# Hybrid block with a mixture of experts: half of the shared expert behind the routed ones, first token rows found ahead of their gates, experts dealt to bodies by router group

### What does this kernel compute?

```python
scores = jax.nn.sigmoid((t @ w_router).astype(jnp.float32))
sel_scores = scores + router_bias.astype(jnp.float32)
grp_score = lax.top_k(sel_scores.reshape(T, N_GROUPS, per_group), 2)[0].sum(-1)
_, g_idx = lax.top_k(grp_score, TOPK_GROUPS)            # 4 of 8 groups
...
_, e_idx = lax.top_k(jnp.where(e_mask, sel_scores, -jnp.inf), TOP_K)   # 8 of 64 experts
w = jnp.take_along_axis(scores, e_idx, axis=1)
w = w / jnp.sum(w, axis=-1, keepdims=True) * ROUTED_SCALE
gates = jnp.zeros((T, N_EXPERTS), jnp.float32).at[jnp.arange(T)[:, None], e_idx].set(w)

def expert(acc, xs):
    wg, wu, wd, g = xs                                   # 1024x256, 1024x256, 256x1024
    h = jax.nn.silu(t @ wg) * (t @ wu)
    return acc + g[:, None] * (h @ wd), None

routed, _ = lax.scan(expert, jnp.zeros_like(t), (w_e_gate, w_e_up, w_e_down, gates.T))
shared = (jax.nn.silu(t @ w_s_gate) * (t @ w_s_up)) @ w_s_down
h = layer_norm(ALPHA * h + routed + shared, ln2_g[l], ln2_b[l])
```

### Which lines change?

- The shared expert runs ahead of the loop for tiles 0 and 1 only (AHEAD). For tiles 2 and 3 it runs behind the last body, from acc transposed anew, with its weights loaded a second time into freed slots.
- The token indices of the first three rounds come from three columns of meta alone (first_slots, first_indices, first_gather), ahead of the gates' columns, which VectorE now computes later; the first body's order is written out.
- A body takes experts b, b + 8, ..., b + 56, so one of each router group (expert, in_places). A token has four groups, so at most four of its experts are in the last body, and rows 0 to 3 of its eight are loaded and added during the last body (early_rows, add_rows). Rows 4 and 5 are loaded alone, 6 and 7 as a pair.
- Tiles 0 and 1 are summed by VectorE alone, the last pair of tiles 2 and 3 by identity products on top of the shared expert's down products.

Its core, with plain renamings left out:

```diff
--- before.py
+++ after.py
...
+        PAIR_AT = {(0, 0): 28672, (0, 2): 38144, (1, 0): 0, (1, 2): 2048,
+                   (2, 0): 28672, (2, 2): 38144, (3, 0): 6144, (3, 2): 6144 + 2048,
+                   (0, 6): 12288 + 2048, (1, 6): 12288 + 4096, (2, 6): 18432, (3, 6): 18432 + 2048}
+        ROW_AT = {(0, 4): 4096, (1, 4): 4096 + 1024, (2, 4): 38144 + 2048, (3, 4): 0,
+                  (0, 5): 6144 + 4096, (1, 5): 6144 + 5120, (2, 5): 12288, (3, 5): 12288 + 1024}
+        ws_gu_2 = at(22528, 2, KD, DE)
+        ws_dn_2 = at(22528 + 4096, 2, DM)
+        hT_2 = at(42240, 2, KD, P)
...
             unit(f"rl{t}", "rl_a", t + 1)
         hidden_units(NT - 1)
         unit(f"rl{NT - 1}", "rl_a", NT)
-        for t in range(NT):
+        for t in range(AHEAD):
             unit(f"sg{t}", "sh_h", t + 1)
-        for t in range(NT):
+        for t in range(AHEAD):
             unit(f"st{t}", "sh_t", t + 1)
+        for t in range(AHEAD):
             unit(f"sd{t}0", "sh_y", 2 * t + 1)
             unit(f"sd{t}1", "sh_y", 2 * t + 2)
 
 
 
-        PE_PAIRS = ((2, 3), (2, 3), (2,), (2,))
-        TAIL_BANKS = ((0, 1), (2, 3), (4, 7), (5, 6))
+        TAIL_BANKS = {2: (4, 7), 3: (2, 3)}
+        FIRST = 400
         number = {u[0]: n for n, u in enumerate(units)}
 
         def made(name):
...
+            def followers(n, last):
+
+                b0 = sp.snap(n % BODIES)
+                ids = [sp.snap(expert(b0, 4 + r)) for r in range(3)]
+                if last:
+                    return ids + [None] * 5
+                b1 = sp.snap((n + 1) % BODIES)
+                ids += [b1] + [sp.snap(expert(b1, r)) for r in range(1, 3)]
+                return ids + [sp.snap(expert(b1, 4 * q + 3)) for q in range(2)]
...
+            def early_rows(i0, n):
+
+
+                written = sp.snap(n * 32)
+                for b in range(XBUF):
+                    sp.wait_ge(Y_ST[b], written)
+                load_rows(0, 0)
+                sp.dma_start(ws_gu_2[:, 0], w_s_gate[0].rearrange("(p k) f -> p k f", k=KD)).then_inc(S["ld_sgu"], 16)
+                sp.dma_start(ws_gu_2[:, 1], w_s_up[0].rearrange("(p k) f -> p k f", k=KD)).then_inc(S["ld_sgu"], 16)
+                sp.wait_ge(S["xt_m"], i0 + 5)
+                load_rows(0, 2)
+                sp.wait_ge(S["gu_m"], 4 * i0 + 16)
+                load_rows(1, 0)
+                load_rows(1, 2)
 
...
+                    if last and r == 3:
+                        early_rows(i0, n)
                     if r and not (last and r > 3):
                         sp.wait_ge(S["dn_m"], 4 * i0 + 4 * r)
-                        reload(n, r - 1, load_down, last)
+                        reload(ids, r - 1, load_down)
...
+            sp.dma_start(ws_dn_2, w_s_down[0].rearrange("(p k) n -> p k n", k=2)).then_inc(S["ld_sdn"], 16)
+            sp.wait_ge(S["early_v"], 1)
+            load_rows(2, 0)
+            sp.wait_ge(S["early_v"], 2)
+            load_rows(2, 2)
+            sp.wait_ge(S["gu_m"], 4 * i_end + 20)
+            load_rows(3, 0)
+            load_rows(3, 2)
+
+            one_more = sp.snap(n_end * 32 + 16)
+            sp.wait_ge(Y_ST[1], one_more)
+            sp.wait_ge(Y_ST[2], one_more)
+            sp.dma_start(ln2_g, ln2_g_in[0:1, :].broadcast_to([P, DM])).then_inc(S["ld_ln2"], 16)
+            sp.dma_start(ln2_b, ln2_b_in[0:1, :].broadcast_to([P, DM])).then_inc(S["ld_ln2"], 16)
 
             stored = sp.snap(n_end * 32 + 32)
             sp.wait_ge(Y_ST[0], stored)
+            load_rows(2, 4)
+            sp.wait_ge(S["early_v"], 3)
+            load_rows(3, 4)
+            sp.wait_ge(S["dn_m"], 4 * i_end + 16)
+            load_rows(0, 4)
+            load_rows(1, 4)
+
+            sp.wait_ge(S["dn_m"], 4 * i_end + 20)
             sp.wait_ge(Y_ST[1], stored)
-            load_pair(0, 2)
+            load_rows(0, 5)
+            load_rows(1, 5)
+            sp.wait_ge(S["gu_m"], 4 * i_end + 24)
+            load_rows(2, 5)
+            load_rows(3, 5)
 
             sp.wait_ge(S["dn_m"], 4 * i_end + 24)
-            load_pair(1, 2)
             sp.wait_ge(Y_ST[2], stored)
-            for t, j in ((0, 3), (1, 3), (2, 3), (2, 2), (3, 2), (3, 3)):
-                load_pair(t, j)
+            for t in range(NT):
+                load_rows(t, 6)
...
+            def first_gather(i):
+                pool.wait_ge(S["pre_v"], i + 1)
+                pool.sem_inc(S["turn_p"], 1)
+                pool.indirect_dma_start(out=xg[:, i, :], out_offset=None, in_=h_rows,
+                                        in_offset=bass.IndirectOffsetOnAxis(ap=idx_p[:, i:i + 1], axis=0),
+                                        bounds_check=last_token, oob_is_err=False).then_inc(X_GA[i], 16)
...
+            def late_rows(t, banks):
+                act.wait_ge(S["late_m"], t - 1)
+                for half in range(2):
+                    copy(hT_2[:, t - 2, 4 * half:4 * half + 4], ps[:, banks[half], :].rearrange("p (k c) -> p k c", c=P))\
+                        .then_inc(S["late_a"], 1)
+            late_rows(2, (0, 1))
+            late_rows(3, (2, 7))
+            for t in (2, 3):
+                act.wait_ge(S["late_m"], t + 1)
+                a.activation(silu_g[:, t - 2], ps[:, t + 1, 0:DE], ACT.Silu).then_inc(S["sh_si"], 1)
+            for t in (2, 3):
+                act.wait_ge(S["late_m"], t + 3)
+                copy(heT[:, t - 2], ps[:, t, 0:DE]).then_inc(S["sh_t"], 1)
...
-            v.tensor_tensor(R[4], R[4], R[5], ALU.add).then_inc(S["ro_sel"], 1)
+            v.tensor_tensor(in_places(chosen), by_group(R[4]), by_group(R[5]), ALU.add).then_inc(S["ro_sel"], 1)
             dve.wait_ge(S["ro_sel"], 1)
             shared_h(0)
 
-            link(v.tensor_tensor(R[5], R[0], R[4], ALU.mult))
+            link(v.tensor_tensor(in_places(R[5]), by_group(R[0]), in_places(chosen), ALU.mult))
             link(v.tensor_reduce(s5[:], R[5], AX.X, ALU.add))
             link(v.reciprocal(s5[:], s5[:]))
             link(v.tensor_tensor(R[5], R[5], per_tile(s5[:]), ALU.mult))
 
             link(v.tensor_scalar(R[5], R[5], ROUTED_SCALE, None, ALU.mult))
-            link(v.tensor_copy(column(6), R[5]))
-            link(v.tensor_tensor_scan(flat(R[6]), keep[:, 0:NT * NE], flat(R[4]), 0.0, ALU.mult, ALU.add))
-            link(v.tensor_scalar(column(5), R[6], -1.0, None, ALU.add))
-            link(v.tensor_tensor(R[5], R[5], column(6), ALU.subtract))
-            link(v.tensor_copy(column(7), R[5]))
-            link(v.tensor_tensor(column(8), R[5], column(7), ALU.subtract))
             shared_h(1)
             dve.wait_ge(S["pos_m"], 1)
             link(v.scalar_tensor_tensor(R[6], ps[:, 7, 0:NT * NE].rearrange("p (t e) -> p t e", e=NE), 1.0,
-                                        R[4], ALU.add, ALU.mult))
-            for c in range(MAXC):
-                ins = v.tensor_scalar(pos_x[:, c * NE:(c + 1) * NE, :].rearrange("p e t -> p t e"), R[6],
-                                      -1.0 - CAP * c, None, ALU.add)
-            link(ins)
+                                        chosen, ALU.add, ALU.mult))
+
+            def positions(c):
+                return v.tensor_scalar(pos_x[:, c * NE:(c + 1) * NE, :].rearrange("p e t -> p t e"), R[6],
+                                       -1.0 - CAP * c, None, ALU.add)
+
+            link(positions(0))
...
+                if first:
+                    hidden(0, 0, 0, True)
+                    indices(1, 1)
+                    placed(3, 3, 0)
+                    indices(2, 2)
+                    placed(4, 4, 0)
+                    indices(3, 3)
+                    placed(5, 5, 0)
+                    hidden(1, 1, 0, True)
+                    indices(4, 4)
+                    y_half(0, 0, 0)
+                for r in range(2 if first else 0, ROUNDS):
+                    y_half(i0 + (r - 1), (r + 5) % ROUNDS, n if r else n - 1)
+                    if last and r == 3:
+                        for key in ((0, 0), (0, 2), (1, 0)):
+                            add_rows(*key)
+                        for key in ((1, 2), (2, 0)):
+                            add_rows(*key)
+                    if last and r == 5:
+                        add_rows(2, 2)
+            def add_rows(t, k):
+                dve.wait_ge(S[f"y_ld{t}{k}"], 16)
+                o = y_in[2, 0][:, 0] if (t, k) in ((2, 0), (2, 2)) else acc[:, t]
+                for j in range(2 if (t, k) in PAIR_AT else 1):
+                    if (t, k, j) == (2, 0, 0):
+                        continue
+                    if (t, k, j) == (3, 0, 0):
+                        dve.wait_ge(S["late_m"], 2)
+                        ins = v.scalar_tensor_tensor(o, o, ALPHA, y_in[t, k][:, j], ALU.mult, ALU.add)
+                    elif k == 6 and j == 1:
+                        ins = v.tensor_tensor_reduce(o, o, y_in[t, k][:, j], 1.0, 0.0, ALU.add, ALU.add,
+                                                     accum_out=sums[:, t, 0:1])
+                    else:
```

(214 more changed lines are left out.)

135 lines of the change are left out of this document (44 added, 91 removed), and 4 rows, old and new, of the table PAIR_AT.

### What does the profiler show before the change?

How to read it: one execution, slowest core, us unless ns; L and a number is a source line. 1 busy time by engine, 2 the same in 40 slices (tenths; PEclk the granted TensorE clock), 3 DMA queues, 4 the chain that set the end, 5 groups by cost and what they waited for, 6 DMA issues and landing times.

```text
span 1035.9 us, 17341 instructions
## 1 busy us (share of the span) xinstructions
PE 961.9 (93%) x6754; PEld 428.5 (41%) x6754; DVE 367.5 (35%) x946; ACT 233.0 (22%) x465; POOL 133.8 (13%) x152
## 2 busy tenths in 40 slices
PE   6999897989999999999999999998999998999953
PEld 3444376765456543333333333333333332343221
DVE  1057899234364841211222111211121221121367
ACT  1224611254242102211112111111111121121102
POOL 3000411110000020211111111111111111111000
PEclk9999899898999999999999999998999998999977
DMA  8014123025102846999999999999999999998892
GB/s 288 1 40 163 40 82 122 1 81 204 52 1 99 347 156 219 370 407 403 415 407 400 421 379 413 387 391 406 360 381 406 359 392 392 366 395 329 320 395 97
DMA packets 59801, 282.01 MB, mean 272 GB/s; under 512 B 9808, under 2 KB 20304, under 8 KB 32752
## 3 DMA queue, kind: packets, MB, share of 16 engines
q1 hardware_dynamic: 45648, 247.76, 60.4%
q0 software_dynamic: 14112, 33.68, 8.5%
HBM read 268.82 MB, written 29.36 MB: 288 GB/s over the span
## 4 chain that ended last, share of the span: by engine, by line
PE 70%; DMA 15%; DVE 11%; ACT 2%; issue 1%; SPq 1%; DVEq 0%; POOLq 0%; ACTq 0%
PE ps L1616 26%; DMA arena<-in_w_e_up 12%; PE ps L1639 12%; PE ps L1487 5%; PE ps L1320 5%; PE ps L1604 3%; DVE arena L946 3%; PE ps L1548 3%; DVE top L944 3%; PE ps L1405 2%; PE ps L1696 2%; PE ps L1541 1%; DMA arena<-in_w_in 1%; PE ps L1457 1%; PE ps L1477 1%
## 5 line engine op out<-in xcount | busy, mean ns | idle before, releaser
L1616 PE MATMUL ps<-arena 128*32 128x512 f32 x3072 | 346.4, 603 | 14.5 <-DMA arena<-in_w_e_up 14.5
L629 ACT ACTIVATE arena<-ps 128x512 f32<-128x512 f32 (+6 forms) x255 | 137.2, 575 | 314.6 <-PE ps L1639 148.7
L1616 PEld LDWEIGHTS ps<-arena 128*32 128x32 f32 x3072 | 95.9, 111 | 223.3 <-issue 206.9
L1639 PE MATMUL ps<-arena 128*32 128x512 f32 x1536 | 173.6, 592 | 0.6 <-ACT arena L629 0.6
L1209 DVE SCALAR_TENSOR_TENSOR arena<-ps,slot_v,arena 128x256 f32<-128x256 f32 x48 | 23.2, 484 | 316.0 <-ACT arena L830 316.0
L599 POOL DMA_INDIRECT y_rows<-arena,idx_s x48 | 48.4, 1009 | 475.5 <-DVE arena L1216 464.5
L1639 PEld LDWEIGHTS ps<-arena 128*32 128x32 f32 x1536 | 49.7, 110 | 115.3 <-issue 114.4
L830 ACT ACTIVATE arena<-ps 128x256 f32<-128x256 f32 x48 | 18.5, 385 | 316.4 <-PE ps L1616 316.4
L1320 PE MATMUL ps<-arena 128*128 128x512 f32 x176 | 81.7, 622 | 7.6 <-ACT arena L698 4.0
L1216 DVE COPY arena<-ps 128x512 f32<-128x512 f32 x48 | 33.2, 692 | 123.6 <-PE ps L1639 123.6
L1604 PEld LDWEIGHTS ps<-ident,arena 128*128 128x128 f32 x384 | 46.5, 194 | 41.5 <-issue 39.9
(11 more groups left out here) (244 smaller groups left out, 742.2 us busy)
## 6 DMA issues: line engine op xcount, KB each, us to landing
arena<-in_w_e_gate SPq DMA_DIRECT2D x64, 1024.0 KB, 9.9
arena<-in_w_e_up SPq DMA_DIRECT2D x64, 1024.0 KB, 21.3
arena<-in_w_e_down SPq DMA_DIRECT2D x64, 1024.0 KB, 20.9
arena<-y_rows SPq DMA_DIRECT2D x16, 1024.0 KB, 11.7
arena<-in_w_in SPq DMA_DIRECT2D x8, 1024.0 KB, 5.2
arena<-in_w_out SPq DMA_DIRECT2D x2, 2048.0 KB, 9.5
arena<-in_x SPq DMA_DIRECT2D x4, 512.0 KB, 5.4
arena<-in_x SPq DMA_DIRECT2D x1, 2048.0 KB, 8.2
```

Source lines behind the costliest of these rows:

```text
L629: return a.activation(o, i, ACT.Copy)
L1616: last = m(ps[c * QUAD:(c + 1) * QUAD, 2 + i2(r), :], xgT[:, i2(r), k * P + c * QUAD:k * P + (c + 1) * QUAD], w[:, :, k], start=k == 0, st ...
L1639: last = m(ps[c * QUAD:(c + 1) * QUAD, 5 + half, :], heT_x[:, i2(r), k * P + c * QUAD:k * P + (c + 1) * QUAD], w[:, k, half * 512:(half + ...
```

### What were the times without the change?

| what | us |
|---|---|
| median of 3 runs (lowest, highest) | 1033.74 (1033.12, 1035.05) |
| the profiled execution's own time, and its span | 1037.7, 1035.9 |
| TensorE (PE) busy in the span | 961.9 (93%) |
| VectorE (DVE), ScalarE (ACT), GpSimd (POOL) busy | 367.5, 233.0, 133.8 |
| from 440 to 600 us: TensorE busy, DMA share | 160.0 of 160, 1.00 |
| DMA traffic | 282.01 MB, mean 272 GB/s |
| chain of waits: PE, DMA, DVE | 70%, 15%, 11% |

### What did the forecast say?

TensorE was taken to limit the stretch ahead of the loop, TensorE and DMA the loop, and a serial chain of scatter, row loads, identity products and VectorE work the tail: 1034 - 16 - 13 + 3 = 1008 us, between 996 and 1022.

### Faster or slower?

The edit hardly moved the run time (-0.29%).

The changed kernel took 1031.48 us (median of 20, 1027.71 to 1033.65) against 1033.51 us (20 runs, 1029.86 to 1036.22): ratio 0.9971, 95% interval 0.9960 to 0.9982, so 3 us faster (0.29%; the two medians lie 2.0 us apart), where 26 us were forecast. The profiled execution took 1032.75 us, its span is 1031.0 us.

The account below looks back on a forecast made before the run.

Parts of the forecast that it names:

- The front: Ahead of the expert loop: shared-expert products removed, first routed product earlier by 17 us, less 1 us: 16 us gained.
- the added row transposition: Ahead of the loop: an extra transposition of rows, costing 1 us of the 17 us booked there.
- The loop: Expert loop: weight loads shift along with the earlier start, rounds and bytes stay the same; zero booked.
- three microseconds come back: Last rounds: VectorE's row additions ahead of awaited copies, and 3 MB of shared weights read again, lose 3 us.
- The tail: Behind the last down product: about 30 us of TensorE work, tile 3's sums near 1013, end 13 us earlier.
- The strongest other way: Tail: serial TensorE work at low clock, 30 us become 60, tail grows by 17; about 1039 us; slower: chance 0.04.

### Why was the prediction wrong?

- **What was measured.** The change made the kernel 3 us (0.29%) faster; 26 us and at least 12 were forecast. The side was right, the size was not. The forecast was 16 us at the front, 3 us lost in the last body, 13 us in the tail. The two traces, whose selections stand within 0.02 us of each other, give 13.0 us by round 2, 13.9 us lost from there to the end of the last down product (983.0 before, 983.9 after), and 5.8 us gained behind it: 4.9 us in all, where 20 executions of each give 3.0.
- **The main cause.** The gain of the earlier start is real, and it is given back from the last body on, where rows are waited for and the DMA engines have 3 MB more to bring: the last down product ends 0.9 us later than in the kernel before. That a shift passes through to the end is shown by starting the loop late with idle products: counted from the router's selection, round 2 came 10.8 us later and the end 10.9, and the kernel took 1042.5 us, 10.4 more than the changed one (1.01%). That bytes hold the end is shown in two steps. With VectorE's row additions moved out of the last body's way the kernel took 1031.05 us, which the intervals do not tell from the changed kernel. The same without the second load of the shared expert's weights, 3 MB, took 1024.34 us: 6.7 us less by the medians and 6.0 by the ratios, and tile 0's last rows were there 6.75 us earlier. So some 6 us of what was lost are this load, as measured in that kernel.
- **The front: 16 us were booked.** The step that failed least. The first routed product was expected near 376 us, behind VectorE's gates and ranks, and started at 375.45, 18 us earlier than before; from round 2 on the shift was 13.0 us. Two things took nearly all of the 5 us between. TensorE stood idle for 6.2 us ahead of it, the granted clock went to half, and the first gate-up took 9.57 us instead of 7.07. That the idle gap did this is shown by filling it with unused products: 7.07 us, and the clock at 1.00. The Trainium skill's page "TensorE: Matmul & The Clock Gate" (Part 1: The HAM clock gate) says that an idle array falls to 1.2 GHz, half of its 2.4; the trace agrees, with a granted clock of 0.50 right behind the gap. And between the first and the second gate-up 3.8 us pass instead of 1.6: the added row transposition, booked at 1 us, came with two short waits (0.48 us each) and cost 2.2.
- **The loop: zero was booked.** Right for rounds 2 to 20, which stand 13.0 us earlier to within 0.02 us. Behind them the shift wandered with the stalls for weights, which both kernels have at the same rounds, and stood at 15.6 us in round 44.
- **The last body: "three microseconds come back" was booked, for the additions and the 3 MB together.** This is the step that failed: from round 2 to the end of the last down product 13.9 us were lost. It took transfers to land soon after they are issued. With the DMA share at 1.00 from 920 to 950 us the rows issued at 929 landed 30 us later, behind weights issued earlier and the shared weights. VectorE waited in order, TensorE idled 8.7 us, the gate-up behind took 9.56 us, and the last round gave back 11.4 us. Round 45 gave back another 4.9 us: a wait for weights of 4.1 us instead of 1.6 and a gate-up of 9.49 us instead of 7.07. That stall is not the second load's doing: without it TensorE waited 3.5 us there and its gate-up took 8.45. The 3 MB alone, at the 400 GB/s that the rows of this stretch show, are 7.5 us by estimate; they measured 6.0 to 6.7, and not in the rounds but behind them, in the landing of the last rows. On each engine transfers of one queue are taken up in ring order, by the Trainium skill's page "DMA: Bandwidth & Descriptors" (Queues, rings and completion order); the trace fits it in that rows issued ahead of the shared weights were there at 953.5 instead of 959.35 us.
- **Taking that wait away gains nothing.** It looks like the loss in the profile, since TensorE's idle time and the slow gate-up behind it make up the 11.4 us. But with the additions moved so that TensorE waited for none of it and the last scatter issued 12.3 us earlier, tile 0's last rows were there 1.4 us earlier, and the time stayed (1031.05 us, ratio 0.9955 against 0.9971, intervals overlapping). The DMA engines were then full from 970 to 990 us, where in the changed kernel their share is 0.75. Without the wait the stream sets the end, at nearly the same time.
- **The tail: 13 us were booked.** This step failed too. It took TensorE's products for the path, 30 us from the last down product to tile 3's sums, with nothing in it for the rows. From the end of the last down product it was 38.3 us, to 1022.2 (before 45.3), and 47.1 us to the end of the span (before 52.9). The path ran through the last rows: scattered at 985.5, landed 6.6 us later, loaded in another 7.5, and there at 999.8 for VectorE, which then needed 28.7 us. The kernel before needed 36.9 us behind 996.5, where its first identity product found its rows; but those were rows of an earlier scatter, so the two moments are not quite the same. Of the 28.7 us some 3 to 4 are their order: tile 3's hidden rows stand behind tile 0's sums, so TensorE waits 6.6 us, ScalarE's squares stand behind the copy that follows, and VectorE idles 3.9 us for the root. With the hidden rows made ahead of the wait the stretch took 24.7 us, and the end, counted from the selection, came 2.9 us earlier.
- **The strongest other way** had the serial late products at the low clock, with 1039 us. The clock did fall in part (0.87 mean from 983 to 1031) and one late set of products took 4.87 us instead of 3.6, but that is a microsecond or two; it did not decide.
- **What stays open.** The 10.4 and the 6.0 us have intervals of 2.7 and some 4.7 us, so the account closes within those only. The second load was taken away only in the kernel whose additions stood behind the loop, not in the changed one itself, where the wait holds the end as well. The changed kernel also loads the second layer norm's weights, 1 MB, in this stretch, where the kernel before had them ahead of the loop; at 400 GB/s that would be 2.6 us, an estimate that no run tests. Nor does any run show what the longer stall in round 45 comes from, or how much dealing the experts by router group is worth by itself.

### What carries over to other kernels?

Work moved from a stretch that TensorE sets to one that looks idle on TensorE pays there in the stretch's own currency: ask what its bytes cost before its products. Where the DMA engines are full, as they were here, a load lands only after what is queued ahead of it, 30 us in one case, and 3 MB read again cost about their time in the stream, 6 to 7 us. And a wait that is removed can be worth nothing where a second chain ends at nearly the same time: look for the landing that the end hangs on, and see whether an experiment moves that. Count both traces from a moment that the change does not touch, as the work ahead of it can differ by some microseconds from one execution to the next.

### What did the runs show of the hardware?

A gap of 6.2 us on TensorE cost 2.5 us in the first gate-up behind it (9.57 instead of 7.07 us), and 8.7 us of idle time cost the same again in the last round (9.56 us). A gap of 4.1 us cost 2.4 us (9.49), and one of 1.6 us nothing (7.07). Filling the first gap with products whose results nobody reads brought it back. At a DMA share of 1.00 a load of 1 MB took up to 30.3 us from issue to landing; at about 400 GB/s the engines move some 12 MB in that time, by estimate.
